# Hybrid encoder layer on eight cores: weight casts issued in gaps of the transfers, the first down weights loaded later, and the order merged by the longest way to the mixer

### What does this kernel compute?

```python
u = rms_norm(h, norm_mix)
proj = u @ w_in                                   # q | k | v | lru_x | lru_gate, 1792 wide
q, k, v, xl, gl = split(proj)
q, k = rope(rms_norm(q, q_norm)), rope(rms_norm(k, k_norm))
attn_out = block_attention(q, k, v)               # 8 query heads, 2 kv heads, head_dim 64, no mask
xc = centred_depthwise_conv(xl, conv_w, conv_b)   # 4 taps
y = rg_lru(xc, forward) + rg_lru(xc, backward)    # gates, decay, scan over the sequence
lru_out = y * gelu(gl)
mixed = concat(rms_norm(attn_out), rms_norm(lru_out))
h = h + mixed @ w_out
u = rms_norm(h, norm_ffn)
h = h + (silu(u @ w_gate) * (u @ w_up)) @ w_down  # d_ff 2816
```

### What was edited?

The model that merges the items is given new rules and new constants; what is computed stays the same.

- A cast is issued when the modelled wire has less than CAST_ROOM of work left, from 58 us on, instead of one every 9.45 us from 150 us. The plan now knows that the first chunk's out, gu and dn items wait for their casts, with a lead of WEIGHT_LEAD.
- The first loads of down weights stand behind gate matmul 12 of the mixer's first chunk, not at its beginning.
- `to_mixer` gives each item the longest way from it to the first gate matmul, and items with a longer way go earlier (TAIL).
- All ranks, the assumed transfer rate, EARLY, the spacing of early steps, the pace that ties attention to the feed-forward matmuls, and the places of the second recurrence (C1_AT) get new values; the larger rings of weight buffers serve from chunk 4, not 5.

```diff
-MID, LATE = 5, 5
+MID, LATE = 4, 4
-EARLY = 54
+EARLY = 50
-KB_PER_US = 200.0
-RELEASE_EARLY = 2.945
-PACE = 8.622
-C1_AT = ((0, 12), (1, 6), (2, 6), (2, 18))
+KB_PER_US = 235.0
+RELEASE_EARLY = 0.469
+PACE = 3.262
+C1_AT = ((0, 4), (0, 20), (1, 20), (2, 6))
...
     if kind == "out":
-        return [("mnm", g, 1, 3), ("res", g)]
+        return [("mnm", g, 1, 3), ("res", g)] + ([("wcast", "wo", 3)] if g == 0 else [])
...
     if kind == "gu":
-        return [("u2", g, 7), ("dn", g - 1, 7, 1)]
+        cast = [("wcast", "wu" if item[3] else "wg", min(item[2] // 2 | 1, 10))] if g == 0 else []
+        return [("u2", g, 7), ("dn", g - 1, 7, 1)] + cast
...
-        return [("gu", g, NFC - 1, 1), ("ff", g, 11 * item[3] + 10)]
+        return [("gu", g, NFC - 1, 1), ("ff", g, 11 * item[3] + 10)] + ([("wcast", "wd", item[2] | 1)] if g == 0 else [])
...
+def to_mixer(of, known):
+    goal = ("gu", 0, 0, 0)
...
+    tail = dict.fromkeys(known, 0.0)
+    for x in reversed(done):
+        t = tail[x] + (3.5 if x[0] in KB else KINDS[x[0]][1] + LAG)
+        for p in prior[x]:
+            tail[p] = max(tail[p], t)
+    return tail
...
-                t = max(t, ends[p])
+                t = max(t, ends[p] + (WEIGHT_LEAD if p[0] == "wcast" else 0.0))
...
         if kind == "wcast":
-            t = max(t, CAST_AT + CAST_STEP * at[kind])
+            t = max(t, CAST_AT + CAST_STEP * at[kind], wire - CAST_ROOM)
...
-            due = t + WORTH * rank - AGE * (t - ready[kind])
+            due = t + WORTH * rank - AGE * (t - ready[kind]) - TAIL * tail[items[at[kind]]]
...
-CAST_AT = 150.0
-CAST_STEP = 9.45
-WORTH = 0.3
-XSQ_AT = 4
+WEIGHT_LEAD = 2.736
+CAST_ROOM = 3.426
+CAST_AT = 58
+CAST_STEP = 0.076
+WORTH = 0.15
+XSQ_AT = 6
-AGE = 0.1
-FEAR = 0.803
+AGE = 0.025
+TAIL = 0.02
+FEAR = 0.515
...
             w_loads([n for n in after_w[None] if w_slot[n] < RING_EARLY[0]])
+        if item == ("gu", 0, 12, 0):
             d_loads([n for n in after_d[None] if d_slot[n] < RING_EARLY[1]])
```

More of the change, by code:

```diff
@@ L111 @@
 }
-RANK = {'xss': 0, 'pj': 6.5, 'qy': 0, 'qz': 0, 'score': 1, 'pv': 3, 'gate': 2, 'mss': 0, 'hss': 0, 'out': 4, 'gu': 6, 'dn': 5, 'xsq': 3, 'xr': 1, 'ev': 1, 'qr': 0, 'exp': 2, 'tanh': 2, 'decay': 2, 'root': 2, 'mr': 2, 'hr': 0, 'hsq': 3, 'gt': 1, 'u': 1.5, 'ev1': 4, 'qm': 0, 'rot': 0, 'o': 0, 'sums': 0, 'tap': 3, 'gx': 3, 'rx': 3, 'scan': 1, 'lro': 5, 'att': 3, 'msq': 2, 'mnm': 0, 'ra': 1, 'hadd': 1, 'u2': 1, 'gs': 0, 'ff': 0, 'hd': 0, 'st': 0, 'tap0': 1, 'cast': 1, 'square': 1, 'both': 1, 'wcast': 2, 'hs': 0, 'x': 2, 'rope': 0, 'q': 0, 'os': 0, 'rs': 0, 'cl': 0, 'zg': 0, 'lrs': 0, 'rec': 0, 'res': 0, 'attl': 0}
+RANK = {'xss': 0, 'pj': 6.5, 'qy': 1, 'qz': 2, 'score': 1, 'pv': 2.5, 'gate': 2, 'mss': 0.5, 'hss': 1, 'out': 4, 'gu': 8, 'dn': 5, 'xsq': 3, 'xr': 2.5, 'ev': 1, 'qr': 0, 'exp': 2, 'tanh': 2, 'decay': 4, 'root': 3, 'mr': 3, 'hr': 1, 'hsq': 4.5, 'gt': 1.5, 'u': 3.5, 'ev1': 5.0, 'qm': 0, 'rot': 0, 'o': 1, 'sums': 3.5, 'tap': 5, 'gx': 1.5, 'rx': 3, 'scan': 0, 'lro': 7.5, 'att': 2.5, 'msq': 2, 'mnm': 0.5, 'ra': 0.5, 'hadd': 1, 'u2': 2, 'gs': 0, 'ff': 0, 'hd': 2, 'st': 0, 'tap0': 2.0, 'cast': 0.5, 'square': 0, 'both': 3.0, 'wcast': 1.5, 'hs': 0, 'x': 2, 'rope': 2, 'q': 0.5, 'os': 0.5, 'rs': 1, 'cl': 0, 'zg': 0, 'lrs': 3.5, 'rec': 3, 'res': 0, 'attl': 2.0}
 KB = {"x": 512, "rope": 512, "q": 128, "os": 256, "rs": 16, "cl": 512, "zg": 512, "lrs": 256, "rec": 512, "res": 2048,
@@ L402, in paced @@
     return [("gu", g, min(fc, NFC - 1), 1)]
-PACE_FROM = 122
+PACE_FROM = 123
 MIX_RING, DOWN_RING = 6, 4
+def to_mixer(of, known):
+    goal = ("gu", 0, 0, 0)
+    prior = {x: [p for p in after(x) if p in known] for x in known}
+    for items in of.values():
+        for x, y in zip(items, items[1:]):
+            prior[y].append(x)
+    done, seen, stack = [], {goal}, [(goal, iter(prior[goal]))]
+    while stack:
+        x, rest = stack[-1]
+        p = next(rest, None)
+        if p is None:
+            stack.pop()
+            done.append(x)
+        elif p not in seen:
+            seen.add(p)
+            stack.append((p, iter(prior[p])))
+    tail = dict.fromkeys(known, 0.0)
[4 more added lines that the diff above has]
+    return tail
 def order_all():
@@ L411, in order_all @@
     known = {x for items in of.values() for x in items}
+    tail = to_mixer(of, known)
     at = {kind: 0 for kind in of}
```

### Where does the old version spend its time?

How to read it: one execution, slowest core, us unless ns; L and a number is a source line. 1 busy time by engine, 2 the same in 40 slices (tenths; PEclk the granted TensorE clock), 3 DMA queues, 4 the chain that set the end, 5 groups by cost and what they waited for, 6 DMA issues and landing times.

```text
span 1978.4 us, 24149 instructions; the slowest of 8 cores (1944.1 to 1978.4 us)
## 1 busy us (share of the span) xinstructions
PE 1771.2 (90%) x8208; PEld 723.0 (37%) x8208; DVE 962.8 (49%) x1209; ACT 1089.0 (55%) x1362; POOL 264.6 (13%) x295
## 2 busy tenths in 40 slices
PE   4888857767589989998999999999999999999997
PEld 2433322222133333333434333343344444444443
DVE  2355747645254654545725465444426545544241
ACT  3657968787675795577656777766612112121010
POOL 2223524423000111011100121200000000000000
PEclk8988978888899999999999999999999999999999
DMA  9548787687625436544546335545377686665622
GB/s 179 177 147 180 144 174 152 147 146 165 193 80 145 131 94 194 172 133 116 150 148 195 110 110 175 164 127 155 112 224 226 177 272 186 192 196 160 186 75 79
DMA packets 145044, 311.00 MB, mean 157 GB/s; under 512 B 19168, under 2 KB 27616, under 8 KB 144256
## 3 DMA queue, kind: packets, MB, share of 16 engines
q1 hardware_dynamic: 129488, 247.96, 43.9%
q0 software_dynamic: 15440, 61.49, 13.7%
HBM read 282.51 MB, written 69.99 MB: 178 GB/s over the span
## 4 chain that ended last, share of the span: by engine, by line
PE 69%; ACT 10%; issue 8%; DMA 7%; DVE 5%; SPq 1%; POOL 0%; ACTq 0%; POOLq 0%; DVEq 0%
PE ps_all L1044 28%; PE ps_all L1054 13%; PE ps_all L971 7%; PE ps_all L1036 5%; PE ps_all L999 5%; PE ps_all L1014 4%; PE ps_all L1015 3%; ACT arena L1113 3%; DMA lr_d<-arena 2%; DMA arena<-rs_d 2%; ACT arena L1124 2%; ACT arena L1066 1%; DMA arena<-rope 1%; PE ps_all L966 1%; DMA rs_d<-arena 1%
## 5 line engine op out<-in xcount | busy, mean ns | idle before, releaser
L1044 PE MATMUL ps_all<-arena 128*128 128x512 bf16 x2816 | 638.0, 381 | 17.4 <-DVE arena L1325 9.5
L1113 ACT ACTIVATE arena<-ps_all 128x1024 bf16<-128x1024 f32 x512 | 501.9, 1024 | 214.8 <-PE ps_all L999 152.6
L1044 PEld LDWEIGHTS ps_all<-arena 128*128 128x128 bf16 x2816 | 270.3, 98 | 363.6 <-issue 50.2
L1163 ACT ACTIVATE arena<-ps_all 128x512 f32<-128x512 f32 x176 | 105.4, 599 | 399.8 <-PE ps_all L1044 398.7
L1054 PE MATMUL ps_all<-arena 128*128 128x512 bf16 x1408 | 315.4, 380 | 0.0
L1325 DVE SCALAR_TENSOR_TENSOR arena<-arena,ps_all 128x512 f32<-128x512 f32 x176 | 120.6, 685 | 252.2 <-ACT arena L1163 252.1
L971 PE MATMUL ps_all<-arena 128*128 128x512 bf16 x832 | 209.1, 402 | 17.4 <-DVE arena L1192 8.0
L1014 PE MATMUL ps_all<-arena 128*65 128x512 bf16 x512 | 203.6, 398 | 16.1 <-ACT arena L1113 13.2
L1015 PE MATMUL ps_all<-arena 128*65 128x512 bf16 x512 | 199.6, 390 | 0.0
L1054 PEld LDWEIGHTS ps_all<-arena 128*128 128x128 bf16 x1408 | 137.0, 98 | 168.7 <-issue 6.7
L999 PE MATMUL ps_all<-arena 64*128 64x512 bf16 x1024 | 164.6, 390 | 34.8 <-ACT arena L1113 34.0
(11 more groups left out here) (76 smaller groups left out, 1510.1 us busy)
## 6 DMA issues: line engine op xcount, KB each, us to landing
arena<-wd_s SPq DMA_DIRECT2D x128, 352.0 KB, 3.5
arena<-wg_s SPq DMA_DIRECT2D x176, 256.0 KB, 2.7
arena<-wu_s SPq DMA_DIRECT2D x176, 256.0 KB, 2.7
arena<-xT SPq DMA_DIRECT2D x64, 512.0 KB, 8.3
arena<-wo_s SPq DMA_DIRECT2D x64, 256.0 KB, 3.5
outT<-arena POOLq DMA_DIRECT2D x64, 256.0 KB, 3.3
xl_d<-arena POOLq DMA_DIRECT2D x32, 256.0 KB, 4.6
gl_d<-arena POOLq DMA_DIRECT2D x32, 256.0 KB, 8.1
```

What stands on the lines that cost most here:

```text
L1044: ins = mm(out, lhsT=wr[w_slot[n]][:, k, :], rhs=u2T[:, k, :], start=k == 0, stop=k == 7)
L1113: q.at(act(out=Pb[i % NPB], in_=bank(pair(i)[0], 1024), func=AF.Exp, scale=0.125)).then_inc(exped, 1)
L1163: q.at(act(out=tg[f % (RING_LATE[2] if late else RING_EARLY[2])], in_=bank(bank_of[("gu", g, item[2], 0)]), func=AF.Tanh, scale=0.5)).then ...
```

### What were the times without the change?

| | |
|---|---|
| median of the runs | 1978.97 us |
| profiled execution | 1979.9 us, span 1978.4 us |
| TensorE busy | 1771.2 us (90%), 8208 matmuls |
| ScalarE, VectorE, GpSimd busy | 1089.0, 962.8, 264.6 us |
| DMA | 311.00 MB, mean 157 GB/s |
| chain that ended last | PE 69%, ACT 10%, issue 8%, DMA 7%, DVE 5% |

### What happened to the run time?

Run time went down by 0.75%.

The changed kernel took 1969.12 us (median of 12 runs) against 1978.2 us for the kernel before (12 runs). Both medians hold some disturbed runs; of the undisturbed ones the ratio is 0.9925, 95% interval [0.9902, 0.9949]: some 15 us faster, within 2%. The prediction stood at 1925 us, 54 us faster.

A forecast was written before the change was run, and what follows sets the result against it. It took the first part, to about 550 us, as held up by waits on small transfers, leaving TensorE idle 152 us; gains of 15, 14, 21 and 8 less 4 made 54 us: 1979 to 1925 us, range 1880 to 1985.

The forecast's parts named there:

- 58 us of gains: Forecast's gains before the mixer: 15 us long store, 14 handover, 21 other idle time, 8 fewer low-clock stretches.
- the first part of the kernel has the room: Up to about 550 us, projections, first recurrence and starting attention: TensorE idles 152 us, busy 398 at clock 0.86.
- the long store of the recurrence: First part: store waiting 32.5 us to land; all but some 6 us should go, winning about 15 us.
- half of the 28 us in which TensorE idles at the handover to the mixer: Handover, 480 to 550 us: of 28 us TensorE idle, 14 us may go.
- casts moved earlier cost 4 us against the input loads: First part: weight casts begun near 58 us give some gain back against input loads, minus 4 us.
- some 29 us would come from other idle time and from fewer stretches of low clock: First part: a fifth of the other 105 idle us, 21 us, and some 8 us for fewer low-clock stretches.
- The strongest way to the other side: Casts crowd stores in GpSimd's queue; a third of 34 left for mixer's first chunk, up to 105 us: 2030; slower 0.13.

### Why was the prediction too hopeful?

The main cause of the small gain: the new order is worth 46 to 48 us, and the weight casts take back about two thirds of it. With 24 of the 34 casts left out of both kernels, the changed one took 1919.6 us and the one before 1967.26 us; with all casts they lie 15 us apart. The same casts cost the old order 19 us (ratio 0.9904) and the new one 50 us (0.9925 to 0.9673). The prediction had summed up 58 us of gains and 4 us for the casts: the gains came out some 10 us smaller, the casts cost 31 us more than before.

- **That the first part of the kernel has the room, and that the new order wins some of it: right.** The last projection matmul came 88 us earlier (470.2 to 382.0 us, median of cores).
- **That the long store of the recurrence would fall from 32.5 to 6 us and win 15 us: wrong.** It fell to 19.0 us, and others like it came to stand on the way to the mixer: a load of 24.4 us, stores of 11.0 and 20.2 us and a store of 33.7 us for 4 KB of sums. I took the long store for an accident of one place; it was what transfers beside casts in flight suffer. The trace of before showed it: its next three stores of the recurrence, between 320 and 394 us, took 17.7 to 26.7 us, off the chain, and with the 24 casts left out of that kernel 4.9 to 5.4.
- **That half of the 28 us in which TensorE idles at the handover to the mixer would go: wrong.** From the last projection to the first output matmul it idled 77 us instead of 33, at a granted clock of 0.74 instead of 0.88; the first output matmul gained 25 of the 88 us. Without the 24 casts it idled 42 us, and 34 in the kernel before. Six down casts went out between 444 and 468 us, the store of the sums landed 34 us after its issue, and VectorE and SyncE, which keep to the plan's order, held the last recurrence behind it. Without these six casts the kernel was 18 us faster still (ratio 0.9833).
- **That casts moved earlier cost 4 us against the input loads: the step that failed, and the term most mis-sized.** They cost the new order 50 us, 31 more than the old, and not against the input loads but against the short transfers before the mixer. Nor did they end earlier: the last one went out at 467.6 us, as before at 467.4. The plan had it at 432 us, but GpSimd issues in order, and its casts stood behind items that waited. The same bytes now fall just where the projections have ended and only short transfers lead on to the mixer. With 88 us less until the projections' end there was less time to hide them in. The Trainium skill, "DMA: Bandwidth & Descriptors", section "Issuing engines are not separate DMA queues", says that DMAs of all engines end on the same 16 DMA engines and interleave there. The trace agrees: SyncE's 4 KB store took 33.7 us beside GpSimd's casts.
- **That some 29 us would come from other idle time and from fewer stretches of low clock: not separated by any run.** Up to 550 us TensorE idled 151 us, as before (152), at a clock of 0.88 instead of 0.86; with the 24 casts left out it idled 108 us at 0.93, and in the kernel before 144 at 0.89.
- **Which part of the change made the gain: neither alone.** With the old cast rule put back into the changed kernel, the ratio to the kernel before was 1.0013: the projections ended some 60 us earlier and the handover took all of it, with casts until 481 us. The new cast rule alone in the kernel before gave 1.0085, slower. Together they gave 0.9925. Either rule changes the whole merged order with it, so this does not price the two parts apart.
- **The strongest way to the other side (casts crowd GpSimd's queue, and the mixer's first chunk waits for its weights) named the right thing at the wrong place.** Casts crowded into that queue, but they hurt before the mixer, not in its first chunk.
- **Left open:** without the 24 casts the handover still takes 107 us in the changed kernel and 76 in the one before; what the other 30 us are was not tried. And of the 30 us by which the first gate tile came earlier, 15 were lost afterwards; without the 24 casts some 10 of 58 were lost likewise. Part of that is work put off: up to its first gate tile the changed kernel has done 24 matmuls fewer than the one before (six attention steps, on every core), some 5 us at 0.22 us each. The rest is open.

### What carries over to other kernels?

When a stage is made to end earlier, look at which transfers fill the time that follows: bulk copies that used to hide behind it now meet the small transfers of the handover, and a term of "contention" has to be sized from the longest landings in the trace, not as a small remainder. A time in a plan does not hold a DMA back: an engine that issues in order lets copies out in a burst behind the item it waited for (here five in 2.5 us), so the first and last start in the trace are what counts. Leaving the bulk transfers out of both versions separates what an order is worth from what contention takes.

### What did the hardware show?

- While casts were in flight, between 440 and 490 us, GpSimd's queue, with nothing but casts in it, took 67.7% of the 16 DMA engines' time and SyncE's queue 8.1%; a load of 128 KB took 27.4 us, against a median of 2.5 us over the run.
- Cutting the pieces of a cast from 32 and 22 KB to 2 and 5.5 KB won some 6 us, which the intervals do not clear: store and read of the sums still took 31 us together, against 36.5. The Trainium skill, "DMA: Bandwidth & Descriptors", section "Queues, rings and completion order", says that a DMA engine goes round its queues by packets, each of several descriptors, and drains a whole packet before it switches. How many pieces made up a packet here no run shows, so the small effect neither bears this out nor speaks against it.
